# Three projection steps cut in halves between the modulation units, in an eight-core mLSTM/gMLP mixer kernel

## The chip, the cores and the metric

The kernel runs on the 8 cores of one Trainium2 chip, each with its own program and data. The time is the device time of the slowest core in microseconds. Before the change it is 825.3 us, the median of three runs (824.74 to 826.11).

## The reference

One layer of a hybrid backbone on 128 context tokens and 2048 latent tokens of width 1024. What matters here is its start:

```
mod = silu(c) @ w_ada + b_ada            # shift, scale, gate; once for c, once for c_ctx
h = rmsnorm(x, norm_g) * (1 + scale) + shift
q, k, v, o, z_a, g_if, u, v_b, z_b, g_a, g_b = split_cols(h @ w_in)
h_a, Cn, nn_, mn = mlstm_bidir(q, k, v, g_if, ...)     # chunks of 128 tokens, both directions
y_a = sigmoid(o) * h_a * silu(z_a)
y_b = u * spatial_gate(v_b, ...) * silu(z_b)
y = rmsnorm(x + gate * ((sigmoid(g_a) * (y_a @ w_pa) + sigmoid(g_b) * (y_b @ w_pb)) @ w_out), norm_f)
```

Every core owns 256 latent and 16 context tokens (272, TOK) and computes their output. For the scan states it also projects k and v of the other 14 chunks of latent tokens (the remote chunks) and of the context.

## The kernel before

Matrices are 1024 wide: eight tiles K of 128 rows. A product in float32 is made of three passes (PASSES) over parts of both operands in a rounded type: high by low, low by high, high by high. So ScalarE makes the high part of each operand by a copy (`whi`, `hown[0]`), and VectorE the low part by a subtraction (`wlo`, `hown[1]`).

**Modulation.** Its weights come in 16 units of 512 KB (`w_mod`), four to a pair j of tiles. `mod_products(m)` is eight small products of unit m (line 859). After four units VectorE copies the pair's row (`take_rows`, line 1298), TensorE turns it into columns (`turn_rows`, four pairs of small products, line 952), and VectorE makes shift and scale of two tiles (`make_mod`), scales them (`modulate_pair`, line 1318), ScalarE makes their high part (`high_pair`, line 693), VectorE the low part (`low_pair`, line 1325).

**Projection.** The work is a list of steps (STEPS). Steps 0 to 3 are q, then o, z, u and so on. A step gives two blocks of 128 output columns for the 272 own tokens: 2 blocks x 8 tiles x 3 passes = 48 products (line 944, and line 869 for step 0). Its weights are two units of 512 KB, unit 2i and 2i+1, four tiles each; each unit is loaded into a ring of six slots (`load`), split by ScalarE (line 666) and VectorE (line 1260), and given back by the semaphore `w_used`. A unit n is loaded when unit n - 6 is used. The outputs go to the PSUM tiles `blk[0]` and `blk[1]` in turn.

**Sums of squares.** A norm unit u is 0 for the own tokens, 1 for the context chunk, 2 to 8 for pairs of remote chunks. For u of 2 or more the path is: two loads of x by SyncE, `square(u)` on ScalarE (line 671), `tree(u)` on GpSimd (three additions, line 557), `sum_squares(u)` on TensorE (four products of one column, line 967), `mean_square(u)` on VectorE (line 1268), `power(u)` on GpSimd (line 567), `spread(u)` on TensorE (line 976), `scale(u)` on VectorE (line 1282). GpSimd does tree(u), power(u), tree(u + 1), ... in this order. The step after which each sum stands is written in STEP_OF; the square is one step earlier, mean_square one later, spread and scale two later:

```
STEP_OF = [0, 1] + [3 + (u - 2) * 9 // 4 for u in range(2, NU)]    # 0, 1, 3, 5, 7, 9, 12, 14, 16
```

**Order.** Every engine runs its list in order and waits on semaphores. Nothing plans at run time. Each engine's list begins with the front (modulation, step 0) written out by hand, then loops over the steps. In that loop VectorE does, for step i: evacuation of step i - 1, mean_square, the splits of units 2i + 3 and 2i + 4 (`ahead`), scale. SyncE loads, for step i, units 6 + 2i and 7 + 2i, stores the output of step i - 1 (`spill`), and loads x chunks.

Of the kernel before, what the change touches and what calls it, by code (L numbers as in the profile page):

```python
# [14 lines left out]
P = 128  # L15
# [29 lines left out]
RING = 6  # L45
MOD_LATE = 12
UNIT = 1024
PASSES = ((1, 0), (0, 1), (0, 0))
# [9 lines left out]
def make_steps():  # L58
# [76 lines left out]
def build(nc):  # L135
# [35 lines left out]
    with top:  # L171
# [162 lines left out]
        first_sq, first_tree, pair32, pair_hi, pair_ready = (sem(n) for n in ("first_sq", "first_tree", "pair32", "pair_hi", "pair_ready"))  # L334
# [74 lines left out]
        STEP_OF = [0, 1] + [3 + (u - 2) * 9 // 4 for u in range(2, NU)]  # L409
# [32 lines left out]
        def ahead(s):  # L442

            if s.i < FIRST["kv"]:
                return [2 * s.i + 3, 2 * s.i + 4]
# [29 lines left out]
        with nc.Block() as block:  # L475

            @block.sync
            def _(sp):
# [5 lines left out]
                def load_mod(j):  # L484
                    for m in range(PER_PAIR * j, PER_PAIR * (j + 1)):
                        sp.dma_start(w_mod_at(m), w_mod[m]).then_inc(m_loaded[m], 16)  # L486
# [29 lines left out]
                sp.wait_ge(m_used, MOD_UNITS)  # L516
                for i in range(FIRST["kv"]):
                    load(RING + 2 * i)
                    if i:
                        spill(STEPS[i - 1])  # L520
# [142 lines left out]
            def _(act):  # L663
# [25 lines left out]
                def high_pair(j):  # L689

                    act.wait_ge(pair32, j + 1)
                    two = slice(2 * j, 2 * j + 2)
                    nc.scalar.activation(hown[0][:, two, 0:TOK], hown_raw[1][:, two, 0:TOK], ACT.Copy).then_inc(pair_hi, 1)

                def evacuate(s):
                    b = blk[s.p]
# [79 lines left out]
                square(0)  # L776
                act.wait_ge(wif_loaded, 16)
                nc.scalar.activation(few_if[0], wif, ACT.Copy).then_inc(wif_hi, 1)
                high_pair(0)
                high_pair(1)  # L780
                split(0)
                high_pair(2)
                split(1)
                high_pair(3)
                split(2)
                for s in STEPS:
# [44 lines left out]
            def _(pe):  # L831
# [18 lines left out]
                def mod_products(m):  # L850
# [6 lines left out]
                    for k in range(4):  # L857
                        q = 32 * k
                        last = nc.tensor.matmul(blk[1][q:q + 32, j % 2, cols], csil[:, 4 * half + k, :], w_mod_at(m)[:, k * DH:(k + 1) * DH],  # L859
# [3 lines left out]
                def first_products(s, K):  # L863

                    uu, k = K // 4, K % 4
                    n = s.units[uu]
                    for f in range(2):
                        for q, (l, r) in enumerate(PASSES):
                            last = nc.tensor.matmul(blk[s.p][:, f, 0:TOK], w_part(l, n)[:, k * DH + f * P:k * DH + (f + 1) * P],  # L869
                                                    hown[r][:, K, 0:TOK], start=(K == 0 and q == 0), stop=(K == KT - 1 and q == 2))  # L870
                    return last
# [13 lines left out]
                def block_products(s, between):  # L885
# [36 lines left out]
                    else:  # L922
# [24 lines left out]

                def turn_rows(j):

                    pe.wait_ge(rows_taken, j + 1)  # L950
                    for n in range(4):
                        last = nc.tensor.matmul(side[1][:, (4 * j + n) * 2:(4 * j + n + 1) * 2], mod_rows[:, j % 2, n * P:(n + 1) * P],
# [184 lines left out]
                for m in range(3):  # L1137
                    mod_products(m)
                pe.wait_ge(const_loaded, 16)
                sum_squares(0)  # L1140
                mod_products(3)
                mod_products(4)
                turn_rows(0)
                spread(0)
                for m in range(5, 9):
                    mod_products(m)
                turn_rows(1)
                for m in range(9, 13):
                    mod_products(m)
                turn_rows(2)  # L1150
                for m in range(13, MOD_UNITS):
                    mod_products(m)
                q0 = STEPS[0]
                pe.wait_ge(w_split, 1)
                pe.wait_ge(pair_ready, 1)
                first_products(q0, 0)
                turn_rows(3)
                for K in range(1, KT):
                    if K % 2 == 0:
                        pe.wait_ge(pair_ready, K // 2 + 1)  # L1160
                    if K == 4:
                        last.then_inc(w_used, 1)
                        pe.wait_ge(w_split, 2)
                    last = first_products(q0, K)
                last.then_inc(w_used, 1)

                for s in STEPS:
                    i = s.i
                    if i == 2:
                        pe.wait_ge(more_const_loaded, 16)  # L1170
                    if i:
                        block_products(s, SCALED_AT[i])
                    for u in SUMS_AT[i]:
# [63 lines left out]
            def _(dve):  # L1237
# [55 lines left out]
                def take_rows(j):  # L1293
# [4 lines left out]
                    nc.vector.tensor_copy(mod_rows[:, j % 2, :], blk[1][:, j % 2, :]).then_inc(rows_taken, 1)  # L1298

                def make_mod(j):  # L1300
# [3 lines left out]
                    then(nc.vector.tensor_tensor(modT[:, four, :], side[1][:, 8 * j:8 * j + 8].rearrange("p (c r) -> p c r", r=2),  # L1304
# [5 lines left out]
                def modulate_pair(j):  # L1310
# [9 lines left out]
                    last.then_inc(pair32, 1)  # L1320

                def low_pair(j):
                    two = slice(2 * j, 2 * j + 2)
# [601 lines left out]
```

## Time and profile before

| | us |
|---|---|
| median of three runs | 825.3 |
| the profiled execution, whole | 826.5 |
| its slowest core (core 4), first to last instruction | 824.9 |
| the other cores | 822.0 to 824.5 |
| TensorE busy on core 4 | 796.0 |
| VectorE, ScalarE, GpSimd busy | 388.2, 275.1, 76.9 |

The profile shows one execution on the slowest core. PE is TensorE's products, PEld its weight loads, DVE is VectorE, ACT ScalarE, POOL GpSimd, SP SyncE; SPq is a queue that issues transfers. L869 is line 869 of the kernel. A row of the timeline begins with its start and its duration in us. The granted clock is 1.00 at 2.4 GHz and 0.50 at 1.2 GHz.

### The profile page before, as it was taken

To read this page: it belongs to the slowest core of one execution; us is meant where nothing else is said; L and a number is where in the kernel's file an instruction comes from. 1 tells how busy PE (TensorE), PEld (TensorE's weight loads), DVE (VectorE), ACT (ScalarE), POOL (GpSimd) and SP (SyncE) were. 2 spreads that over 40 slices of the span, in tenths; PEclk is the share of its full clock that TensorE was granted. 3 is DMA by queue.
4 is the path that set the end of the run, shared out by engine and by line. 5 is a ranking of instruction groups with operands and counts; after the bars stand their busy time and mean duration, and the time that the engine had idled before them with its cause. 6 is when DMAs were issued, how large, how long until landed. Compare 5 with 4: busy or idle time off the path is not lost.

```text
span 824.9 us, 13165 instructions; the slowest of 8 cores (822.0 to 824.9 us)
## 1 busy us (share of the span) xinstructions
PE 796.0 (96%) x5064; PEld 714.0 (87%) x5064; DVE 388.2 (47%) x657; ACT 275.1 (33%) x403; POOL 76.9 (9%) x74
## 2 busy tenths in 40 slices
PE   3799999999999999999999999999999999999995
PEld 1499999999988888888888888887999999999995
DVE  1665777967631224322522233313354745576763
ACT  1256777686530112110310121111335313232342
POOL 0035543300000000000000000000010000000001
PEclk9699999999999999999999999999999999999997
DMA  8999888657850003100310024300477554445851
GB/s 263 333 254 301 243 213 236 184 170 189 200 168 1 1 1 102 52 1 1 103 49 3 1 81 147 104 0 7 131 219 226 158 156 129 121 121 136 180 166 54
DMA packets 29885, 107.39 MB, mean 130 GB/s; under 512 B 3544, under 2 KB 3800, under 8 KB 28544
## 3 DMA queue, kind: packets, MB, share of 16 engines
q1 hardware_dynamic: 26208, 90.44, 38.6%
q0 software_dynamic: 3328, 14.85, 6.2%
q10 hardware_dynamic: 288, 1.26, 0.6%
q8 instruction: 41, 0.67, 0.3%
q14 instruction: 20, 0.16, 0.1%
HBM read 97.22 MB, written 9.32 MB: 129 GB/s over the span
## 4 chain that ended last, share of the span: by engine, by line
PE 93%; DMA 3%; SPq 2%; DVE 1%; issue 0%; ACT 0%; DVEq 0%; POOL 0%; ACTq 0%; POOLq 0%
PE blk L899 37%; PE blk L944 31%; PE blk L915 8%; PE side L1027 5%; DMA mod_b<-w_mod 2%; PE side L1065 2%; PE side L1063 1%; SPq L486 1%; DMA wlo_raw<-w_units 1%; PE side L1044 1%; PE side L999 1%; PE blk L881 1%; PE blk L869 1%; PE side L1085 1%; PE blk L859 0%
## 5 line engine op out<-in xcount | busy, mean ns | idle before, releaser
L899 PE MATMUL blk<-whi,hrem 128*128 128x512 f32 x896 | 283.1, 392 | 0.0
L899 PEld LDWEIGHTS blk<-whi,hrem 128*128 128x128 f32 x896 | 168.3, 188 | 37.7 <-issue 1.7
L1260 DVE TENSOR_TENSOR wlo<-wlo_raw,whi 128x1024 fp32r<-128x1024 f32 x111 | 140.3, 1283 | 87.2 <-ACT whi L666 84.5
L899 PE MATMUL blk<-wlo,hrem 128*128 128x512 f32 x448 | 174.9, 390 | 0.0
L944 PE MATMUL blk<-hown,whi 128*128 128x272 f32 (+1 forms) x848 | 170.0, 296 | 0.0
L666 ACT ACTIVATE whi<-wlo_raw 128x1024 fp32r<-128x1024 f32 x111 | 114.7, 1052 | 76.9 <-DMA wlo_raw<-w_units 76.8
L944 PEld LDWEIGHTS blk<-hown,whi 128*128 128x128 f32 x848 | 136.6, 188 | 0.1
L944 PE MATMUL blk<-hown,wlo 128*128 128x272 f32 (+1 forms) x424 | 128.1, 302 | 0.0
L1348 DVE SCALAR_TENSOR_TENSOR kslot<-blk,ew,kslot 128x256 fp32r<-128x256 f32 x56 | 27.0, 483 | 214.8 <-ACT vslot L717 214.8
L715 ACT ACTIVATE kslot<-blk,ew 128x256 fp32r<-128x256 f32 x56 | 26.5, 474 | 259.2 <-PE blk L899 244.0
L899 PEld LDWEIGHTS blk<-wlo,hrem 128*128 128x128 f32 x448 | 84.2, 188 | 17.2
L944 PEld LDWEIGHTS blk<-hown,wlo 128*128 128x128 f32 x424 | 79.8, 188 | 3.1 <-issue 2.9
L915 PE MATMUL blk<-whi,hown 128*128 128x256 f32 x384 | 70.2, 282 | 0.0
L915 PEld LDWEIGHTS blk<-whi,hown 128*128 128x128 f32 x384 | 59.5, 188 | 0.1
L915 PE MATMUL blk<-wlo,hown 128*128 128x256 f32 x192 | 53.9, 281 | 0.0
L1027 PEld LDWEIGHTS side<-vslot,kslot 128*128 128x128 f32 x336 | 44.1, 190 | 2.3
L1027 PE MATMUL side<-vslot,kslot 128*128 128x258 f32 x336 | 44.7, 282 | 0.0
L557 POOL TENSOR_TENSOR hrem_raw<-hrem_raw 128x1024 f32<-128x1024 f32 (+2 forms) x21 | 40.6, 1935 | 12.1 <-ACT hrem_raw L671 10.1
L915 PEld LDWEIGHTS blk<-wlo,hown 128*128 128x128 f32 x192 | 36.1, 188 | 0.1
L587 POOL DMA_DIRECT2D state_d<-run_state x4 | 2.2, 542 | 347.0 <-DVE run_state L1413 347.0
L944 PE MATMUL blk<-hown,whi_end 128*128 128x272 f32 x144 | 27.6, 289 | 0.0
L1411 DVE SCALAR_TENSOR_TENSOR run_state<-side,cst,run_state 128x514 f32<-128x514 f32 x28 | 20.9, 746 | 6.8 <-PE side L1027 6.1
(275 smaller groups left out, 953.5 us busy)
## 6 DMA issues: line engine op xcount, KB each, us to landing
wlo_raw<-w_units SPq DMA_DIRECT2D x111, 512.0 KB, 5.0
hrem_raw<-x_rem SPq DMA_DIRECT2D x14, 512.0 KB, 8.2
mod_a<-w_mod SPq DMA_DIRECT2D x12, 512.0 KB, 15.1
own_d<-stage SPq DMA_DIRECT2D x20, 272.0 KB, 6.0
wlo_end_raw<-w_units SPq DMA_DIRECT2D x9, 512.0 KB, 6.3
hrem_raw<-w_gate SPq DMA_DIRECT2D x4, 1024.0 KB, 7.7
run_state<-state POOLq DMA_DIRECT2D x4, 514.0 KB, 6.7
state_d<-run_state POOLq DMA_DIRECT2D x4, 514.0 KB, 6.8
```

Source lines behind the costliest of these rows:

```text
L486: sp.dma_start(w_mod_at(m), w_mod[m]).then_inc(m_loaded[m], 16)
L557: op = nc.gpsimd.tensor_tensor(lower, lower, upper, ALU.add)
L666: nc.scalar.activation(w_part(0, n), w_raw(n), ACT.Copy).then_inc(w_hi, 1)
L715: nc.scalar.activation(kslot[m % SLOTS][0], b[:, c, 0:DH], ACT.Copy, scale=ew[:, 2 * s.g + c, s.j:s.j + 1])
L899: last = nc.tensor.matmul(b[:, c, :], hrem[l][:, 2 * s.g + c, K, :], w_part(r, n)[:, k * 512:(k + 1) * 512], start=(K == 0 and q == 0), st ...
L915: last = nc.tensor.matmul(out, hown[l][:, K, lo:lo + P], w_part(r, n)[:, k * DH:(k + 1) * DH], start=(K == 0 and q == 0), stop=(K == KT - ...
L944: last = nc.tensor.matmul(b[:, f, 0:hi - lo], w_part(l, n)[:, k * DH + f * P:k * DH + (f + 1) * P], src[r][:, K, lo:hi], start=(K == 0 and ...
L1027: last = nc.tensor.matmul(side01[:, a, 0:DV], kslot[m % SLOTS][l][:, a * P:(a + 1) * P], vslot[m % SLOTS][r], start=(c == 0 and q == 0), s ...
L1065: last = nc.tensor.matmul(out, qs[:, d, a, t * P:(t + 1) * P], Sh[h % 2][:, d, a, :], start=False, stop=(a == HT - 1))
L1260: nc.vector.tensor_tensor(w_part(1, n), w_raw(n), w_part(0, n).bitcast(F32), ALU.subtract).then_inc(w_split, 1)
L1348: nc.vector.scalar_tensor_tensor(out=kslot[m % SLOTS][1], in0=b[:, c, 0:DH], scalar=ew[:, 2 * s.g + c, s.j:s.j + 1], in1=kslot[m % SLOTS][ ...
L1411: nc.vector.scalar_tensor_tensor(out=st[:, 0, :, :], in0=side01[:, :, 0:DE], scalar=role[:, 0, 2 * s.g, 0:1], in1=st[:, 0, :, :], op0=ALU. ...
```

## The change

Steps 0, 1 and 2 each take their two units as n and n + 3, so that the first halves of all three use units 0, 1, 2. The first halves are placed between modulation units 10 to 15, the second halves after the fourth turn. Step 2 writes into the PSUM tile `side01`, so the modulation rows move to `side[1]` and `side[2]` and the turned columns to `side[3]`. Four products of 128x128 (`keep_busy`) stand ahead of the first half step, after units 7, 9 and 10. Splits and high and low parts of the own tokens go by tile instead of by pair. SyncE's order of loads changes. STEP_OF becomes 0, 2, 4, 5, 7, 9, 12, 14, 16: the context's sum goes into the middle of step 3 (the code at `if s.i == EARLY`), the first remote pair's from after step 3 to after step 4, the others stay.

```diff
+EARLY = 3
+    for n in range(EARLY):
+        steps[n].units = [n, n + EARLY]
...
+        def block_of(s):
+            return side01 if s.i == 2 else blk[s.p]
+        def mod_bank(j):
+            return side[1 + j % 2]
...
-        STEP_OF = [0, 1] + [3 + (u - 2) * 9 // 4 for u in range(2, NU)]
+        STEP_OF = [0, EARLY - 1, EARLY + 1] + [3 + (u - 2) * 9 // 4 for u in range(3, NU)]
...
             if s.i < FIRST["kv"]:
-                return [2 * s.i + 3, 2 * s.i + 4]
+                return [n for n in (2 * s.i + 3, 2 * s.i + 4) if n >= 2 * EARLY]
...
-                load_mod(2)
+                load_mod(2, 1, 2)
                 load(0)
-                load_mod(3)
+                load_mod(2, 3, 4)
                 load(1)
+                load_mod(3, 1, 2)
                 load(2)
+                load_mod(3, 3, 4)
+                load(3)
+                load(4)
+                load(5)
                 sp.dma_start(x1, x_ctx).then_inc(x_loaded[1], 16)
-                load(3)
+                load(RING)
                 sp.dma_start(cst[:, N_FIRST:], consts[:, N_FIRST:]).then_inc(more_const_loaded, 16)
+                load(RING + 1)
                 load_x(2, 0)
                 load_x(2, 1)
-                load(4)
-                load(5)
                 sp.wait_ge(m_used, MOD_UNITS)
-                for i in range(FIRST["kv"]):
+                for i in range(1, FIRST["kv"]):
...
                     uu, k = K // 4, K % 4
                     n = s.units[uu]
+                    if k == 0:
+                        pe.wait_ge(w_split, n + 1)
+                    pe.wait_ge(tile_ready, K + 1)
...
+                                if s.i == EARLY:
+                                    sum_squares(1)
...
+                def keep_busy(n, bank):
+                    for _ in range(n):
+                        nc.tensor.matmul(bank[:, 0:P], ident, ident, start=True, stop=True)
...
+                mod_products(7)
+                keep_busy(1, blk[0][:, 0, :])
+                mod_products(8)
                 turn_rows(1)
+                mod_products(9)
+                keep_busy(2, blk[0][:, 0, :])
+                mod_products(10)
+                keep_busy(1, blk[0][:, 0, :])
+                first_products(STEPS[0], 0)
+                first_products(STEPS[0], 1)
+                mod_products(11)
+                first_products(STEPS[0], 2)
+                first_products(STEPS[0], 3)
+                mod_products(12)
                 turn_rows(2)
+                mod_products(13)
+                first_products(STEPS[1], 0)
...
+                first_products(STEPS[1], 3)
+                mod_products(14)
+                pe.wait_ge(xhat_done, 1)
+                first_products(STEPS[2], 0)
+                mod_products(15)
+                first_products(STEPS[2], 1)
                 turn_rows(3)
+                first_products(STEPS[2], 2)
+                first_products(STEPS[2], 3)
+                first_products(STEPS[0], 4)
...
+                first_products(STEPS[2], 7)
                 for s in STEPS:
                     i = s.i
-                    if i == 2:
+                    if i == EARLY:
                         pe.wait_ge(more_const_loaded, 16)
-                    if i:
+                    if i >= EARLY:
                         block_products(s, SCALED_AT[i])
+                    if i == EARLY:
+                        pe.wait_ge(*block_read(STEPS[2]))
+                    for u in SUMS_AT[i] if i >= EARLY else []:
...
 # VectorE, the front
+                make_mod(1)
+                split(0)
+                modulate_pair(1)
                 low_pair(1)
                 take_rows(2)
-                split(0)
+                split(1)
                 make_mod(2)
                 modulate_pair(2)
                 low_pair(2)
+                split(2)
                 take_rows(3)
                 make_mod(3)
+                split(3)
                 modulate_pair(3)
-                split(1)
                 low_pair(3)
-                split(2)
+                split(4)
+                split(5)
```

## Rows read from the trace of the kernel before

**Rows 1.** The page: busy time by engine, and a transfer's size and us to landing.
```profile
PE 796.0 (96%) x5064; PEld 714.0 (87%) x5064; DVE 388.2 (47%) x657; ACT 275.1 (33%) x403; POOL 76.9 (9%) x74
...
wlo_raw<-w_units SPq DMA_DIRECT2D x111, 512.0 KB, 5.0
```
**Rows 2.** Waits of TensorE from 48 us to the end: us, times, longest.
```profile
PE blk L944 <- DVE mglo L1391: 1.7, 1, 1.7
```
**Rows 3.** Timeline of TensorE at the front: start, duration, line, tiles, count.
```profile
20.45 1.74 PE L976 MATMUL side<-cst,rcol 128*128 128x128 f32 x6
...
34.13 1.08 PE L859 MATMUL blk<-mod_b,csil 128*32 128x256 f32 x8 [3.89 <-DMA mod_b<-w_mod]
...
39.66 0.60 PE L869 MATMUL blk<-hown,wlo 128*128 128x272 f32 x1
...
41.18 1.29 PE L952 MATMUL side<-cst,mod_rows 128*128 128x2 f32 x8
...
60.92 0.29 PE L944 MATMUL blk<-hown,wlo 128*128 128x272 f32 x1
```
**Rows 4.** Timeline of SyncE: issue of weight unit 0 and of x_ctx.
```profile
12.37 1.90 SPq L482 DMA_DIRECT2D wlo_raw<-w_units  x1
...
22.75 1.09 SPq L509 DMA_DIRECT2D x<-x_ctx  x1
```
**Rows 5.** Transfers of these two issues: size, us from issue to landing.
```profile
wlo_raw<-w_units SPq DMA_DIRECT2D x1, 512.0 KB, 18.3
...
x<-x_ctx SPq DMA_DIRECT2D x1, 512.0 KB, 20.0
```
**Rows 6.** Chain of waits at the front: start, duration, what.
```profile
14.31 19.58 DMA mod_b<-w_mod
```
**Rows 7.** Timeline of ScalarE and VectorE, 39 to 46 us.
```profile
39.45 1.04 ACT L666 ACTIVATE whi<-wlo_raw 128x1024 fp32r<-128x1024 f32 x1
...
40.29 0.68 DVE L1298 COPY mod_rows<-blk 128x512 f32<-128x512 f32 x1
...
43.12 1.13 DVE L1318 TENSOR_SCALAR hown_raw<-hown_raw,modA,modT 128x16 f32<-128x16 f32 x4
...
45.30 0.72 DVE L1325 TENSOR_TENSOR hown<-hown_raw,hown 128x544 fp32r<-128x544 f32 x1
```
**Rows 8.** Timeline of TensorE (sums of pairs 2 and 3) and GpSimd.
```profile
67.19 0.50 PE L967 MATMUL side<-cst,hrem_raw 128*128 128x1 f32 x4
...
80.18 0.50 PE L967 MATMUL side<-cst,hrem_raw 128*128 128x1 f32 x4
...
70.72 1.55 POOL L567 TENSOR_TENSOR rcol<-rcol,neghalf 128x2 f32<-128x2 f32 x1 [5.85 <-DVE rcol L1268]
73.34 6.50 POOL L557 TENSOR_TENSOR hrem_raw<-hrem_raw 128x1024 f32<-128x1024 f32 x3 [1.07 <-ACT hrem_raw L671]
...
120.12 5.58 POOL L557 TENSOR_TENSOR hrem_raw<-hrem_raw 128x1024 f32<-128x1024 f32 x3 [5.74 <-ACT hrem_raw L671]
```
**Rows 9.** Timeline of ScalarE, VectorE and SyncE, 64 to 71 us.
```profile
66.98 1.06 ACT L666 ACTIVATE whi<-wlo_raw 128x1024 fp32r<-128x1024 f32 x1 [4.04 <-DMA wlo_raw<-w_units]
...
68.14 1.23 DVE L1260 TENSOR_TENSOR wlo<-wlo_raw,whi 128x1024 fp32r<-128x1024 f32 x1 [3.88 <-ACT whi L666]
...
70.42 0.15 DVE L1268 TENSOR_SCALAR rcol<-side 128x2 f32<-128x2 f32 x1
...
64.19 0.33 SPq L482 DMA_DIRECT2D wlo_raw<-w_units  x1
```
**Rows 10.** Transfers: the issue at 64.19, and all of 60 to 75 us.
```profile
wlo_raw<-w_units SPq DMA_DIRECT2D x1, 512.0 KB, 8.1
...
wlo_raw<-w_units SPq DMA_DIRECT2D x4, 512.0 KB, 7.5
```
**Rows 11.** Stretches: length, busy us by engine, granted TensorE clock, DMA share, GB/s.
```profile
30.00:34.00 4.00, 0.24 (x4) 0.00 (x0) 2.84 (x5) 1.31 (x2) 0.00 (x0) 0.50 1.01 351
41.80:45.00 3.20, 3.03 (x24) 2.81 (x24) 2.21 (x7) 0.65 (x2) 0.00 (x0) 1.00 0.96 323
```

More of the change, by code:

```diff
@@ L482, in load, with load_mod @@
                     sp.dma_start(w_raw(n), w_units[n]).then_inc(w_loaded[SLOT[n]], 16)
-                def load_mod(j):
-                    for m in range(PER_PAIR * j, PER_PAIR * (j + 1)):
+                def load_mod(j, *which):
+                    for n in which or range(1, PER_PAIR + 1):
+                        m = PER_PAIR * j + n - 1
                         sp.dma_start(w_mod_at(m), w_mod[m]).then_inc(m_loaded[m], 16)
@@ L858, in mod_products @@
                         q = 32 * k
-                        last = nc.tensor.matmul(blk[1][q:q + 32, j % 2, cols], csil[:, 4 * half + k, :], w_mod_at(m)[:, k * DH:(k + 1) * DH],
+                        last = nc.tensor.matmul(mod_bank(j)[q:q + 32, cols], csil[:, 4 * half + k, :], w_mod_at(m)[:, k * DH:(k + 1) * DH],
                                                 start=(half == 0), stop=(half == 1), tile_position=(0, q))
@@ L951, in turn_rows @@
                     for n in range(4):
-                        last = nc.tensor.matmul(side[1][:, (4 * j + n) * 2:(4 * j + n + 1) * 2], mod_rows[:, j % 2, n * P:(n + 1) * P],
+                        last = nc.tensor.matmul(side[3][:, (4 * j + n) * 2:(4 * j + n + 1) * 2], mod_rows[:, j % 2, n * P:(n + 1) * P],
                                                 sum_parts, start=True, stop=True)
@@ L1136, in _ @@
                 pe.wait_ge(c_silu, 1)
-                for m in range(3):
-                    mod_products(m)
+                mod_products(0)
                 pe.wait_ge(const_loaded, 16)
+                mod_products(1)
                 sum_squares(0)
+                mod_products(2)
+                spread(0)
                 mod_products(3)
@@ L1157, in _ @@
-                turn_rows(3)
[L1158 to L1165, printed above, removed]
+                mod_products(5)
+                mod_products(6)
+                mod_products(7)
+                keep_busy(1, blk[0][:, 0, :])
@@ L1303, in make_mod @@
                     dve.wait_ge(mod_turned, j + 1)
-                    then(nc.vector.tensor_tensor(modT[:, four, :], side[1][:, 8 * j:8 * j + 8].rearrange("p (c r) -> p c r", r=2),
+                    then(nc.vector.tensor_tensor(modT[:, four, :], side[3][:, 8 * j:8 * j + 8].rearrange("p (c r) -> p c r", r=2),
                                                  b_ada[:, four].unsqueeze(2).broadcast_to([P, 4, 2]), ALU.add))
@@ L1319, in modulate_pair @@
                                                            modT[:, shift_of(k), r:r + 1], ALU.mult, ALU.add)
-                    last.then_inc(pair32, 1)
+                        last.then_inc(tile32, 1)
                 def low_pair(j):
-                    two = slice(2 * j, 2 * j + 2)
-                    dve.wait_ge(pair_hi, j + 1)
-                    nc.vector.tensor_tensor(hown[1][:, two, 0:TOK], hown_raw[1][:, two, 0:TOK], hown[0][:, two, 0:TOK].bitcast(F32),
-                                            ALU.subtract).then_inc(pair_ready, 1)
+                    for k in (2 * j, 2 * j + 1):
+                        dve.wait_ge(tile_hi, k + 1)
+                        nc.vector.tensor_tensor(hown[1][:, k, 0:TOK], hown_raw[1][:, k, 0:TOK], hown[0][:, k, 0:TOK].bitcast(F32),
+                                                ALU.subtract).then_inc(tile_ready, 1)
                 def low(c):
@@ L1685, in _ @@
                 take_rows(0)
+                scale(0)
                 make_mod(0)
-                scale(0)
                 modulate_pair(0)
+                low_pair(0)
                 take_rows(1)
-                low_pair(0)
-                make_mod(1)
-                modulate_pair(1)
                 then(nc.vector.memset(wif_wide[:, :, :], 0.0))
@@ L1702, in _ @@
                 low_pair(2)
+                split(2)
                 take_rows(3)
                 make_mod(3)
+                split(3)
                 modulate_pair(3)
-                split(1)
                 low_pair(3)
-                split(2)
+                split(4)
+                split(5)
                 for s in STEPS:
@@ L1712, in _ @@
                         evacuate(STEPS[i - 1])
-                    if i == 1:
+                    if i == EARLY:
                         dve.wait_ge(more_const_loaded, 16)
```

57 lines of the change are left out of this document (30 added, 27 removed).

## The prediction, made before the changed kernel ran

> **What bounds the kernel now.** I read the page first. TensorE is busy for 96% of the span [rows 1], and the list of what TensorE waited for, from 48 us to the end, holds hardly more than a wait of 1.7 us near the end [rows 2]. So from 48 us on the time is the sum of TensorE's work, and a change at the front is worth exactly as much earlier as the stream gets past the last place that can hold it. TensorE's timeline of the front comes next [rows 3]: there the engine idles. It waits 3.89 us for modulation unit 12, and starts projection step 0 only at 39.66; step 3 begins at 60.92. Then SyncE's timeline, the times to landing and the chain say what it waits for there [rows 4 to 6]: the loads of 512 KB land one after the other. The 13th of them (weight unit 0) is issued at 12.37 and lands 18.3 us later, at 30.7; the 14th at 33.9; the 20th (x_ctx) at 22.75 + 20.0 = 42.75. That is (42.75 - 33.9) / 6 = 1.48 us each. Last I looked at the side chain that feeds the remote pairs' sums [rows 8, 9], because the diff moves it.
>
> **The front.** The change gives TensorE three half steps (3 x 24 products) to do while it waits for modulation units, and changes the order of the loads. By place in SyncE's queue: before, unit 15 was load 17; now weight units 0, 1 and 2 stand ahead of it, so it is load 19 and lands at 42.75 - 1.48 = 41.3 instead of about 38. That is 3 us later, the price of the change. The order gives 35.4 for unit 12 (load 15), 33.9 for weight unit 1 (load 14), 38.3 for weight unit 2 (load 17). Along TensorE: unit 12 and its turn to 37.4, unit 13 to 38.3, the first half of step 1, 24 products at 0.128 us. That price is (67.19 - 60.92 - 0.14) / 48: step 3 of before, less 0.14 for the two small products of a spread inside it, an estimate at two places of a large product each [rows 3, 8]; it gives 41.4. Weight unit 1 is split by 33.9 + 1.04 + 1.22 + 0.2 = 36.4, in time [rows 7, 9]. Unit 14 to 42.3, a quarter of step 2's first half to 43.1, unit 15 to 44.0, then VectorE's copy of the rows (0.68, beside the next six products) [rows 7] and the four turns (1.0, my estimate from the 1.29 of the row at 41.18, part of it at the low clock): the fourth turn ends at T = 45.6, if TensorE has its full clock. For comparison the fourth turn ended at 42.47 before [rows 3].
>
> The clock is the first unknown. Before, it was at its lower level, 1.2 GHz, from 28 to 41.8 us, and six products took 1.52 us, from 39.66 to 41.18, instead of 0.77 [rows 3, 11]. Staying low to the end would double both early half steps and put T at 51; full all the way gives 45.6. The new order leaves TensorE little to wait for from 30 us on and the clock came back 7.7 us after work resumed at 34.13, so I take low for most of step 0's first half: T = 46.5.
>
> The four filler products are of the kind of the spread (six in 1.74, 0.29 us each) [rows 3] and stand where unit 10 or the split of weight unit 0 is awaited; I cost them at nothing, and at 1.2 us if that cover is gone.
>
> After T, VectorE has the last pair ahead of it: make_mod 0.55, split of unit 3 (1.22; it was load 20 and its ScalarE half is done), modulate 1.13, ScalarE's high part and the low parts (0.72), splits of units 4 and 5 (1.22 each) [rows 7, 9]. So TensorE's second half of step 0 starts at T + 1.9, step 1's, which waits for the split of unit 4, at T + 5.0, then step 2's, and step 3 begins at T + 11.0 = 57.5. The order on VectorE is good here: pieces of 0.36 us by tile, where a whole pair was waited for. Against 60.92 the front gains F = 3.4 us (bounds: 4.3 with T = 45.6, and -1.1 with T = 51).
>
> **Where the gain ends.** The diff moves the sums of pair u = 2 from after step 3 to after step 4, but u = 3 keeps its place after step 5 (the list in STEP_OF). The two are not independent. GpSimd works in order: tree(2), power(2), tree(3). power(2) needs mean_square(2) on VectorE, which needs TensorE's sum. Before, there were two steps between the two sums, 67.19 to 80.18 [rows 8]; now there is one, and the chain does not fit in it. After TensorE's sum of pair 2: 0.5 for the sum, 0.1, 0.3 from mean_square to power, power 1.55, tree 6.50, 0.1 [rows 8, 9] = 9.05 us, while the step between takes 6.3. Step 3 and 4 take 6.27 each, so the sum of pair 3 can start at 57.5 + 12.5 + 9.05 = 79.05 at the earliest. Before it started at 80.18. The gain of 3.4 has shrunk to 1.1, and TensorE has a new wait of about 2.7 us on GpSimd. In general this start is T + 32.55, and it equals 80.18 at T = 47.6.
>
> A second path leads to the same place. mean_square(2) stands on VectorE behind the split of the second unit of the next step and scale(1). Before, this was unit 10: landed at 66.9, ScalarE's start 66.98, mean_square at 70.42, 3.44 us after it [rows 9]. Now, one step later, it is unit 12. SyncE issues unit 12 when the first half of step 3 is used: before 64.19 with step 3 at 60.92 [rows 3, 9], so now 57.5 + 3.3 = 60.8. From issue to landing this load took 8.1 us before, the median of the four in that stretch was 7.5, and over the whole kernel it is 5.0 [rows 1, 10]. With 7.5 it lands at 68.3, mean_square(2) at 71.8, power at 72.1, tree(3) from 73.65 to 80.15, and the sum at 80.25. With 5.0 this path ends at 77.75 and the first one binds; with 8.1 again, at 80.85. A full queue made it 18.3 at the front [rows 5], but with a dozen loads outstanding, where here there are four or five; as the upper end I take 10, which gives 82.75. I take 7.5, the median of the nearest rows. This path is the later one: the sum of pair 3 starts at 80.25 against 80.18. Nothing is left of the front's gain. (Before, tree(3) began at 73.34, released by ScalarE's square of its own two loads [rows 8]; these stand ahead of unit 12 in SyncE's list, so they stay ahead of this path.)
>
> Behind that sum the kernel is as before: pair 4's sum stays after step 7, with two steps in between, the context's scaling, modulation and gates move by one step each with the same instructions, and TensorE waits for none of it. ScalarE and VectorE pay the per-tile operations (4 more small ones each) beside TensorE's half steps. So 0.1 us on the execution profiled, 826.5; it lies 1.2 above the median of the runs shown, 825.3, which I use as the base: **825.4 us**.
>
> One page bears on the length of tree(3). tree took 6.50 us with VectorE's splits beside it and 5.58 where VectorE did little [rows 8]. By the Trainium skill, "SBUF — State Buffer", section "SBUF: two separate sides", GpSimd shares a port pair with VectorE and an operation of VectorE with two SBUF inputs holds it for its whole length; the splits are such. By that rule tree(3) stays at its long form wherever splits fall on it; if they did not, both paths would end 0.9 earlier and the time would be 824.5.
>
> **Rivals.** (A) The loads are quick and the clock is up: unit 12 lands in 5 to 6 us and T is 45.6. Then the first path binds: 45.6 + 32.55 = 78.15, 2.0 earlier, 823.3 us. For it: the backlog of landings before was built by transfers that the new order spreads. Against: 7.5 to 8.1 us in this very stretch. (B) The other side: the new wait of 2.7 to 4 us in front of pair 3's sum lets TensorE's clock fall. Before, it fell to 1.2 GHz around the wait of 3.89 us and was low until 41.8, 7.7 us after work resumed [rows 3, 11]. Low for half of that or all of it, with dense products, costs 1.9 to 3.9: 827.3 to 829.3, say 828.0 us. It decides once the wait is near the 3.9 of that row; against it, that stretch had sparse products around the wait, this one has dense ones. The Trainium skill, "TensorE: Matmul & The Clock Gate", section "HAM oscillation — how this bites in real kernels", says that a wait for data in the midst of products sends the clock down, and that the products behind it start at the low level: by it B is the case, at the same 828.0. (C) The front stays at the low clock: T near 50, sum at 82.5, 2.4 later: 827.7 us. (D) The sums do not bind, as power and tree overlap the step in a way I do not see, and F is kept whole: 821.9 us.
>
> **How the numbers follow.** Forecast 0.50, A 0.20, B 0.15, C 0.08, D 0.07. A difference of 0.2% (1.65 us) is about what can be told from none. Forecast spreads over 823.9 to 826.9 and gives mostly "same"; A gives faster or just the same, D faster, B and C slower. Faster 0.27, same 0.49, slower 0.24. The range reaches into A and B: 822.8 to 828.2.
>
> **What would show it.** Unit 15's products near 43 to 45 us and step 3's first product between 56.5 and 58.5: the front is right. A wait of TensorE in front of the four small products of the sum at the end of step 5, released by tree's last operation on GpSimd, 2.7 us or more: the new bound is right. The start of that sum at 79 to 81.5 against 80.18 is the whole forecast; which path set it shows in whether VectorE's mean_square(2) follows TensorE's sum at once or the split of unit 12. The clock's level behind that wait tells B. Wrong is the forecast if that sum starts before 78.5 or if TensorE waits for anything behind it.

## The result: slower, 829.8 us against 825.5

The changed kernel takes 829.8 us (median of five, 828.68 to 830.12), the kernel before 825.5 beside it (824.74 to 826.11): a ratio of 1.0049, 95% interval [1.0035, 1.0064]. The forecast was no change, 825.4 with a range to 828.2: the measured time lies above that range. In some executions of every version the cores of one die run at a lower clock and the time is 2 to 13% longer; medians and ranges here leave these out. The profiled execution took 829.81 (before 826.5), and the page is that of core 7.

The page of the changed kernel, its first lines:

```profile
span 828.0 us, 13218 instructions; the slowest of 8 cores (824.0 to 828.0 us)
...
PE 799.0 (97%) x5072; PEld 716.1 (86%) x5072; DVE 388.1 (47%) x661; ACT 276.0 (33%) x407; POOL 78.6 (9%) x74
```

On this core TensorE was busy for 795.5 us before and is for 799.0 now, 3.5 us longer, with eight more instructions only, the four fillers (each shows as two records). Time went into slower products, not only into a wait. The view of the cores shows how the eight differ (span, mean granted clock):

```profile
core 4: 824.4 us, clock 0.994
...
core 7: 828.0 us, clock 0.988
```

Core 4 is half a microsecond shorter than before (824.9), core 7 is 6.0 longer (822.0 before). The longest wait of TensorE on core 7 from 24 us to the end, and the only one on a transfer (us in total, times, longest):

```profile
PE side L998 <- POOL hrem_raw L571: 5.9, 1, 5.9
...
PE side L879 <- DMA mod_a<-w_mod: 0.7, 1, 0.7
```

The wait of 3.89 us for modulation unit 12 of [rows 3] is gone here (0.40 of it is left on core 4, below). The first line answers to nothing in [rows 2]: it is the new wait, in front of pair 3's sum. TensorE's timeline has it in place, on core 7 (sums of pairs 2, 3 and 4):

```profile
68.75 0.58 PE L998 MATMUL side<-cst,hrem_raw 128*128 128x1 f32 x4
...
81.39 0.98 PE L998 MATMUL side<-cst,hrem_raw 128*128 128x1 f32 x4 [5.92 <-POOL hrem_raw L571]
...
97.99 0.50 PE L998 MATMUL side<-cst,hrem_raw 128*128 128x1 f32 x4
```

From pair 3's sum to pair 4's, two steps with the same work, it is 16.60 us, where before it was 93.17 - 80.18 = 12.99 (core 4; pair 3's is in [rows 8]). The stretches of core 7 say why (length, busy us of TensorE, its loads, VectorE, ScalarE and GpSimd, granted TensorE clock, DMA share, GB/s):

```profile
77.00:78.00 1.00, 0.00 (x0) 0.00 (x0) 0.82 (x1) 0.59 (x3) 0.86 (x2) 1.00 0.83 193
78.00:81.00 3.00, 0.00 (x0) 0.00 (x0) 2.45 (x3) 2.82 (x2) 2.86 (x2) 0.50 0.87 328
81.00:84.00 3.00, 2.60 (x12) 2.64 (x13) 1.44 (x3) 2.64 (x6) 1.28 (x2) 0.50 0.05 19
84.00:88.30 4.30, 4.30 (x21) 4.30 (x21) 1.02 (x1) 0.00 (x0) 4.16 (x3) 0.51 0.00 0
88.30:92.00 3.70, 3.70 (x31) 3.70 (x31) 2.35 (x2) 0.18 (x1) 1.11 (x2) 1.00 0.57 147
```

The clock falls to 1.2 GHz in the wait, at 78.0, and comes back at 88.3, 7 us after work resumed. While it is low TensorE gets through 21 records in 4.30 us, against 31 in 3.70 behind it. DMA falls idle (SyncE issues nothing between 76.0 and 88.5, as its next load needs a part that the slow step still uses), but TensorE waits for none of its loads afterwards. All eight cores fell around this wait, for 3.4 us on four, 6.8 on three, 10.2 on core 7. On cores 3, 5, 6 and 7 the fall came inside the wait; on cores 0, 1, 2 and 4, with the short falls, only 0.2 to 1.3 us after TensorE had gone on.

**The place is the predicted one.** Core 4 of the changed kernel, the core of the rows of before. Its TensorE (unit 12 and its turn, last turn, step 3, sums of pairs 2, 3, 4):

```profile
34.63 0.64 PE L879 MATMUL side<-mod_b,csil 128*32 128x256 f32 x8 [0.40 <-DMA mod_b<-w_mod]
...
43.69 1.02 PE L983 MATMUL side<-cst,mod_rows 128*128 128x2 f32 x8
...
56.01 0.28 PE L970 MATMUL blk<-hown,wlo 128*128 128x272 f32 x1
...
68.55 0.52 PE L998 MATMUL side<-cst,hrem_raw 128*128 128x1 f32 x4
79.84 0.85 PE L998 MATMUL side<-cst,hrem_raw 128*128 128x1 f32 x4 [4.61 <-POOL hrem_raw L571]
...
84.92 0.61 PE L1007 MATMUL side<-cst,rcol 128*128 128x128 f32 x4
...
91.42 0.61 PE L1007 MATMUL side<-cst,rcol 128*128 128x128 f32 x4
...
94.88 0.50 PE L998 MATMUL side<-cst,hrem_raw 128*128 128x1 f32 x4
```

Step 3 starts 4.9 us earlier than in [rows 3], and pair 3's sum at 79.84 against 80.18 [rows 8]: the gain has gone into the wait of 4.61 in front of it. Over the eight cores, the mean start of pair 3's sum is 80.24 (before 80.15), and that of pair 4's is 95.62 (before 93.15). That is 2.4 us lost between the two. About 0.5 of it is work that changed sides: both spreads, of pairs 2 and 3 (84.92 and 91.42), stand behind the sum of pair 3 now, where before the first, at 76.71, stood ahead of it; it could have been done in the wait and isn't. The rest, 1.9 as a mean, is the clock. The last core past pair 4's sum was core 2 before, at 94.75, and is core 7 now, at 97.99: 3.2 us, and the slowest span grew by 3.1, the profiled time by 3.3. (The median grew by 4.3, as the profiled execution of before lay 1.0 above its own median.)

### The profile page after: what moved, and what is told of

It reads as the page before. It is cut to its first block, busy times and chain, and to the rows that moved or that the text cites. A ratio compares the mean times of both kernels' runs of the same rounds, so it can differ in the third digit from the quotient of the medians.

```text
span 828.0 us, 13218 instructions; the slowest of 8 cores (824.0 to 828.0 us)
## 1 busy us (share of the span) xinstructions
PE 799.0 (97%) x5072; PEld 716.1 (86%) x5072; DVE 388.1 (47%) x661; ACT 276.0 (33%) x407; POOL 78.6 (9%) x74
## 3 DMA queue, kind: packets, MB, share of 16 engines
q1 hardware_dynamic: 26208, 90.44, 35.4%
## 4 chain that ended last, share of the span: by engine, by line
PE 91%; DMA 4%; SPq 1%; POOL 1%; DVE 1%; issue 1%; ACT 1%; DVEq 0%; POOLq 0%; ACTq 0%
PE blk L923 37%; PE blk L970 29%; PE blk L939 8%; PE side L1058 5%; DMA mod_a<-w_mod 2%; PE side L1096 2%; DMA hrem_raw<-x_rem 1%; PE side L1094 1%; PE blk L892 1%; PE side L1075 1%; SPq L497 1%; PE side L1030 1%; PE blk L905 1%; POOL hrem_raw L571 1%; PE side L892 1%
## 5 line engine op out<-in xcount | busy, mean ns | idle before, releaser
L970 PE MATMUL blk<-hown,whi 128*128 128x272 f32 (+1 forms) x800 | 163.1, 299 | 0.0
L970 PEld LDWEIGHTS blk<-hown,whi 128*128 128x128 f32 x800 | 130.9, 191 | 0.1
L970 PE MATMUL blk<-hown,wlo 128*128 128x272 f32 (+1 forms) x400 | 122.3, 306 | 0.0
L970 PEld LDWEIGHTS blk<-hown,wlo 128*128 128x128 f32 x400 | 76.4, 191 | 3.0 <-issue 2.9
L1058 PE MATMUL side<-vslot,kslot 128*128 128x258 f32 x336 | 44.7, 282 | 0.0
L939 PEld LDWEIGHTS blk<-wlo,hown 128*128 128x128 f32 x192 | 36.1, 188 | 0.1
L719 ACT ACTIVATE stage<-blk 128x544 f32<-128x544 f32 x20 | 12.4, 622 | 38.8 <-PE blk L970 38.7
L970 PE MATMUL blk<-hown,whi_end 128*128 128x272 f32 x128 | 24.5, 289 | 0.0
```

Of the source, the lines that this page charges most:

```text
L719: nc.scalar.activation(stage[n % 3], b[:, :, 0:TOK], ACT.Sigmoid).then_inc(stage_act if s.kind in BY_ACT else z_sig, 1)
L939: last = nc.tensor.matmul(out, hown[l][:, K, lo:lo + P], w_part(r, n)[:, k * DH:(k + 1) * DH], start=(K == 0 and q == 0), stop=(K == KT - ...
L970: last = nc.tensor.matmul(b[:, f, 0:hi - lo], w_part(l, n)[:, k * DH + f * P:k * DH + (f + 1) * P], src[r][:, K, lo:hi], start=(K == 0 and ...
L1058: last = nc.tensor.matmul(side01[:, a, 0:DV], kslot[m % SLOTS][l][:, a * P:(a + 1) * P], vslot[m % SLOTS][r], start=(c == 0 and q == 0), s ...
```

## Experiments

The theory after this: (W) moving pair 2's sum to one step ahead of pair 3's makes a wait that eats the front's gain, and the fall of TensorE's clock at that wait is most of the loss. The rivals: (F) the front's new order itself costs something, in transfers or in operations by tile; (L) what is late is the landing of unit 12, not the spacing of the sums.

**The same front without the neighbouring sums.** All sums two steps apart, no other edit.

```diff
-        STEP_OF = [0, EARLY - 1, EARLY + 1] + [3 + (u - 2) * 9 // 4 for u in range(3, NU)]
+        STEP_OF = [0, 2, 4, 6, 8, 10, 12, 14, 16]
```

> The changed kernel with the sums two steps apart everywhere: STEP_OF = 0, 2, 4, 6, 8, 10, 12, 14, 16, so that a whole step more lies between the sums of pair 2 and pair 3; the front is untouched. Theory (the wait of 4 to 6 us in front of pair 3's sum, and the clock that falls in it, eat the front's gain): no wait of TensorE at that sum, the granted clock stays full from 35 us on, and the front's gain is kept; on core 4 step 3 begins 4.9 us earlier than before, so 825.5 - 4.9 = 820.6 us, 819.5 to 822. Rival (the time is lost in the front or in the loads, and the wait only shows it): 825 us or more, with the wait moved to another sum or to a split.

Measured: 823.1 us (822.59 to 823.65), ratio to before 0.9969 [0.9957, 0.998]. No core waits over 1 us at any of these sums, and no clock falls between 36 us and the last 12. So the loss comes with the neighbouring sums, as W has it, and F falls. But the time is neither the 820.6 expected nor within its range to 822. The view of the cores (span, clock):

```profile
core 5: 822.1 us, clock 0.995
core 6: 821.3 us, clock 0.995
core 7: 816.5 us, clock 0.996
```

From the sum of the context (norm unit 1, in the middle of step 3; called pair 1 from here on) to the end it is the same on them, 62.37 to 822.1 on core 5 and 57.89 to 816.5 on core 7, 759.7 and 758.6 us. They differ in the front: on cores 5 and 6 the clock came up only at 35.5 and 34.9 us, on core 7 at 25.5. The length of the products shows it, here the eight of a modulation unit on core 5, then on core 7:

```profile
26.35 1.08 PE L879 MATMUL side<-mod_a,csil 128*32 128x256 f32 x8
...
26.95 0.64 PE L879 MATMUL side<-mod_a,csil 128*32 128x256 f32 x8
```

The granted clock does not: the views show 1.00 on both cores for this stretch, and so the mean clocks above hardly differ. At the front they show a low level only once the clock has been up. So the times at which the clock first came up are taken, here and below, from the first products that ran at the full rate. My 820.6 had one front for all; the time is that of the core with the worst.

**The neighbouring sums in the old front.** The kernel before, with pair 2's sum after step 4 and pair 3's after step 5.

```diff
-        STEP_OF = [0, 1] + [3 + (u - 2) * 9 // 4 for u in range(2, NU)]
+        STEP_OF = [0, 1, 4] + [3 + (u - 2) * 9 // 4 for u in range(3, NU)]
```

> The kernel before with one part of the change alone: pair 2's sum after step 4 instead of step 3 (STEP_OF = 0, 1, 4, 5, 7, ...), the front and the loads as before. Theory (the sums of pairs 2 and 3 one step apart are too close for power and tree): pair 2's sum at 73.6, pair 3's at 73.6 + 9.05 = 82.7 against 80.18, a wait of about 2.6 us on GpSimd; 828 us if the clock stays up, 829 to 831 if it falls in the wait. Rival (the wait comes only because the front is early): 825.5 us and no wait above 0.5 us.

Measured: 830.6 us (829.32 to 831.39), ratio 1.0059 [1.0044, 1.0073]. As expected if the clock falls: the whole loss of the change and more, without its front. The wait is shorter here, 2.16 or 2.17 us on six of the cores, and the clock fell on five, 1, 2, 3, 5 and 7 (spans 825.4 to 828.7), and not on 0, 4 and 6 (822.6 to 823.8). TensorE on core 1, which fell (sums of pairs 2, 3, 4):

```profile
73.44 0.50 PE L967 MATMUL side<-cst,hrem_raw 128*128 128x1 f32 x4
82.77 0.98 PE L967 MATMUL side<-cst,hrem_raw 128*128 128x1 f32 x4 [2.68 <-POOL hrem_raw L557]
99.29 0.50 PE L967 MATMUL side<-cst,hrem_raw 128*128 128x1 f32 x4
```

and on core 4, which did not:

```profile
72.05 0.50 PE L967 MATMUL side<-cst,hrem_raw 128*128 128x1 f32 x4
80.88 0.58 PE L967 MATMUL side<-cst,hrem_raw 128*128 128x1 f32 x4 [2.17 <-POOL hrem_raw L557]
94.39 0.50 PE L967 MATMUL side<-cst,hrem_raw 128*128 128x1 f32 x4
```

The start of pair 3's sum to that of pair 4's: 16.52 us against 13.51. That is the price of the fall, 3.0 us, two cores of one execution side by side. With the sums two steps apart it is 12.99: the other 0.5 is the spread that stands behind the sum instead of ahead of it.

**The wait filled with products.** The changed kernel, with 18 filler products (128 x 128, of the identity) ahead of pair 3's sum, and a wait for VectorE's last use of the PSUM tile that they write.

```diff
+FILL = 18
...
+                    if i == STEP_OF[3]:
+                        pe.wait_ge(mod_made, PAIRS)
+                        keep_busy(FILL, side[3])
```

> The changed kernel with 18 more filler products of 128x128 on TensorE just ahead of pair 3's sum, into side[3], whose columns are free by then. They take 18 x 0.18 = 3.2 us at the full clock, less than the wait of 3.8 to 5.9 us, so the sum comes when it came. Theory (part of the loss is the clock, which falls because TensorE idles there): pair 3's sum stays at 79 to 82 us, the clock stays full behind it, pair 4's sum follows 13.0 us later instead of 15.0 (core 4) to 16.6 (core 7), and the time is 2 to 3.5 us less, 826.3 to 827.8 us. Rival (the clock falls for another reason, or its low stretch costs nothing): 829.8 us.

Measured: 827.2 us (826.23 to 827.91), ratio 1.002 [1.0011, 1.003], 2.6 us less than the changed kernel, as W expects. TensorE on core 7 (fillers, sums of pairs 3 and 4):

```profile
75.57 4.18 PE L978 MATMUL side<-cst 128*128 128x128 f32 x36
81.39 0.58 PE L999 MATMUL side<-cst,hrem_raw 128*128 128x1 f32 x4 [1.65 <-POOL hrem_raw L572]
94.90 0.50 PE L999 MATMUL side<-cst,hrem_raw 128*128 128x1 f32 x4
```

Pair 3's sum starts where it did on this core of the changed kernel, at 81.39, and pair 4's comes 3.1 us sooner, with the same work between them. The clock stayed at 2.4 GHz on seven cores; core 4 fell all the same, with 1.49 us of the wait left (15.0 us between its sums). Products that compute nothing make the kernel faster here; what the rows behind them show changed is the clock. But the time is still 1.7 above the kernel before, so the clock is not the whole loss: 0.5 of these 1.7 is the spread behind the sum, and the rest isn't taken apart. (The fillers took 4.18 us and not the 3.2 expected; on five cores that left 0.2 us of the wait at most.)

**The second path taken away.** The changed kernel, with VectorE's mean_square(2) ahead of the split of unit 12 instead of behind it.

```diff
                     for u in ROOTS_AT[i]:
-                        mean_square(u)
+                        if u != 2:
+                            mean_square(u)
...
-                    for n in ahead(s):
+                    for at, n in enumerate(ahead(s)):
+                        if at == 1 and i == STEP_OF[2]:
+                            mean_square(2)
```

> The changed kernel with VectorE's mean_square(2) moved up, from behind the split of unit 12 and scale(1) to between the splits of units 11 and 12. Theory (the later of the two paths, through the landing of unit 12, sets pair 3's sum): mean_square(2) follows pair 2's sum at once (69.2 on core 4 instead of 71.95), power at 69.5, tree(3) from 71.05 to about 77, pair 3's sum at 77 to 78 instead of 79.8, a wait of 1.5 to 3 us, and 826 to 827.5 us if the clock still falls, 824 to 825 us if the shorter wait lets it stay. Rival (tree(3) is held by the squares of pair 3, or by GpSimd's own queue): pair 3's sum stays at 79.8 and the time at 829.8 us.

Measured: 825.8 us (825.08 to 829.15), ratio 1.0011 [0.9999, 1.0022], 4.0 less than the changed kernel and between the two times expected. TensorE on core 0:

```profile
68.00 0.50 PE L998 MATMUL side<-cst,hrem_raw 128*128 128x1 f32 x4
77.13 0.58 PE L998 MATMUL side<-cst,hrem_raw 128*128 128x1 f32 x4 [2.47 <-POOL hrem_raw L571]
90.63 0.50 PE L998 MATMUL side<-cst,hrem_raw 128*128 128x1 f32 x4
```

The two sums are now 9.1 us apart on every core, and the wait is 2.4. This is the first path of the prediction, alone. In the changed kernel they are 10.5 to 12.6 apart, so there the second path bound: L is right about what set the length of the wait, and W about where it comes from, as it is still there with L's part taken away. Four cores fell (1, 2, 5, 7) and four did not; their spans are 823.7 to 824.8 against 819.4 to 823.9.

**Pair 2's sum one step back.** The changed kernel with pair 2's sum after step 3, so that it is pairs 1 and 2 that are neighbours.

```diff
-        STEP_OF = [0, EARLY - 1, EARLY + 1] + [3 + (u - 2) * 9 // 4 for u in range(3, NU)]
+        STEP_OF = [0, 2, 3] + [3 + (u - 2) * 9 // 4 for u in range(3, NU)]
```

> The changed kernel with pair 2's sum back after step 3 (STEP_OF = 0, 2, 3, 5, 7, ...), so the spacing 3, 5, 7 of before, with the early front. Theory (GpSimd's in-order tree and power need two steps from one sum to the next): now the sums of the context, in the middle of step 3, and of pair 2, at its end, are too close: power(1) ends near 60, tree(2) near 66.5, step 3 near 62 on a core like core 4; a wait of 4 to 4.5 us at pair 2's sum, the clock falls in it on most cores, pair 3's sum at 79 to 82, 826 to 830 us. Rival (only the spacing of pairs 2 and 3 mattered): the front's gain is kept, 821 to 823 us.

Measured: 830.1 us (827.97 to 830.65, three executions), ratio 1.005 [1.0036, 1.0065]. TensorE on core 5 (sums of pairs 1, 2, 3):

```profile
61.83 0.28 PE L998 MATMUL side<-cst,hown_raw 128*128 128x1 f32 x2
...
69.73 0.98 PE L998 MATMUL side<-cst,hrem_raw 128*128 128x1 f32 x4 [4.50 <-POOL hrem_raw L571]
...
85.75 0.50 PE L998 MATMUL side<-cst,hrem_raw 128*128 128x1 f32 x4
```

The wait of 4.3 to 4.5 us stands in front of pair 2's sum now, as expected, all eight cores fall there, and the time is that of the changed kernel. (Pair 3's sum, expected at 79 to 82, came at 80.9 to 81.6 on three cores and at 84.6 to 85.8 on the five that fell for longer.) It is not this pair or that one: two sums on neighbouring steps cost a wait.

**The front's clock.** In the spread version the slow cores were those whose clock came up late at the front. If so, more filler products between the modulation units should help: two of them at four places (units 3, 5, 6, 7), four at the same places, and none at all, the change's own four taken out.

```diff
                 mod_products(4)
                 turn_rows(0)
+                keep_busy(2, blk[0][:, 0, :])
                 mod_products(5)
```

> The kernel with the sums two steps apart (e1_spread) and eight more filler products, two each ahead of modulation units 3, 5, 6 and 7, where TensorE waits for the loads. Theory: the clock is up by 26 us on all cores, step 3 begins at 54.5 to 56 us on all, the slowest core gains up to 4 us: 819.5 to 821.5 us. Rival (the low level on two cores was not for want of products there): 823 us, with one or two cores still low until 35 us.

> As e5_more with four filler products at each of the four places instead of two. Theory: a core that is still low at 1.2 GHz pays 4 x 0.3 us for them in a place where units land 1.5 us apart, so modulation can slip by 1 us, but the clock comes up more surely: 819.5 to 821.5 us, within 1 us of e5_more. Rival: 823 us or more, the fillers delaying the modulation chain on each core.

> The kernel with the sums two steps apart (e1_spread) and without the four filler products. Theory (the clock in the front is what holds the slowest core: two of eight cores of e1_spread ran at 1.2 GHz until 35 us and began step 3 some 4.5 us later than the rest): without fillers more cores stay low for longer, the slowest core begins step 3 at 59 to 62 us, 823.5 to 826 us. Rival (the fillers do nothing for the clock and cost their own time): 823.1 us or a little less.

Measured: two more at each place, 823.6 us, ratio 0.9984 [0.9975, 0.9993]; four, 825.6, ratio 1.0005 [0.9996, 1.0014]; none, 822.2, ratio 0.9962 [0.995, 0.9975]. In all three it was the rival's time that came and the theory missed: the order is the reverse. More fillers do hold the clock: with four at each place no core was low behind 29.8 us. But they are in the way. TensorE on core 3 of that kernel:

```profile
24.10 0.64 PE L879 MATMUL side<-mod_a,csil 128*32 128x256 f32 x8
24.66 1.16 PE L977 MATMUL blk<-cst 128*128 128x128 f32 x8
25.75 0.64 PE L879 MATMUL side<-mod_a,csil 128*32 128x256 f32 x8
26.32 1.16 PE L977 MATMUL blk<-cst 128*128 128x128 f32 x8
27.41 0.64 PE L879 MATMUL side<-mod_a,csil 128*32 128x256 f32 x8
```

Real and filler products follow each other with no gap: in this stretch TensorE has no slack left that a filler could use. Pair 1's sum starts at 59.8 to 63.9 us on the eight cores of this kernel, at 57.9 to 62.4 in the spread one.

**With and without the fillers on one chip, and the spread alone.** The last two versions again beside each other, and beside them the kernel before with nothing but its sums spread (`STEP_OF = [0, 1, 4, 6, 8, 10, 12, 14, 16]`).

> The kernel before with only the list of the sums spread: pair 2's sum after step 4 instead of 3, pairs 3, 4 and 5 after steps 6, 8 and 10 instead of 5, 7 and 9. The old front, two steps between all pairs' sums. Theory I (before had no wait at these sums, so spreading them gives it nothing, and the gain of the spread version of the changed kernel is its front's): 825 to 826 us, within 0.2% of before. Rival theory II (the spread itself is worth something, as the sums of before, two steps apart, were just in time and their trees delayed something behind): below 824 us. From 1 and the spread changed kernel's 823.1 the front's halves are then worth 2.0 to 3 us, against 3.4 predicted for them.

> The changed kernel with its sums spread (after steps 4, 6, 8, 10) and without its four filler products, on one chip beside the version with them. Theory I (the fillers are part of TensorE's path, which is nearly full from 24 us on, and do not keep its clock up): 0.3 to 1.2 us less than with them, 822 to 823 us. Rival theory II (0.8 us less in another job was a difference of chips): equal within 0.2 us.

> The changed kernel with its sums spread and its four filler products kept, for comparison with the version without them on the same chip. Both theories: 822.8 to 823.7 us; the profile has 0 to 2 cores whose clock comes up only after 33 us.

Measured: before with spread sums 825.0 us, ratio 0.9997 [0.9988, 1.0006]; changed, spread, no fillers 821.8 (821.67 to 822.58), 0.9958 [0.9945, 0.9971]; changed, spread, with its fillers 823.1, 0.9972 [0.9961, 0.9983]. So the fillers cost 1.3 us, a little more than expected. Spreading gives the old kernel nothing, so the front alone is worth 3.1 us, or 1.8 with the fillers. The cores without fillers:

```profile
core 3: 820.2 us, clock 0.993
...
core 7: 817.5 us, clock 0.994
```

and with them:

```profile
core 1: 821.0 us, clock 0.995
core 2: 817.7 us, clock 0.994
```

With fillers four cores have their clock at 25.9 to 27.1 us and are at pair 1's sum by 58.4 to 58.9; the other four get it to stay at 33.7 to 36.1 (none to two were expected so late) and are there at 60.8 to 62.1. Without them it comes to stay between 31.2 and 35.2, and the sum at 58.7 to 61.2. Fillers make some cores better and others worse, and the worst counts. The version without fillers and with spread sums is the best seen, 3.5 us under before and 8.0 under the changed kernel, which ran on another chip.

## Why the prediction was wrong

Step by step, on core 4:

- The landings hold: unit 12 was put at 35.4 (34.4 measured), unit 15 at 41.3 (40.7).
- T, the end of the fourth turn, was put at 46.5, or 45.6 with the clock up all the way. It was 44.7, with the clock up from 25.4 us. The choice of a low clock for step 0's first half was wrong for this core, and right for cores 0, 2 and 6, which were low for 3.4 us around 30 us. Step 3 at T + 11.0 was measured at T + 11.3. So F, 3.4 in the sum, was 4.9 on core 4. It moved nothing, for the reason below.
- The first path, 9.05 us from one sum to the next, is 9.1 where it binds (mean_square early). The wait of 2.7 that was drawn from it is 0.5 too long, as the sum of pair 2 itself (0.5) stands between the two and TensorE isn't idle in it: 2.2 by the prediction's own numbers, 2.4 measured.
- The second path bound, as forecast. Here are its members on core 4, on GpSimd and VectorE:

```profile
72.25 1.56 POOL L581 TENSOR_TENSOR rcol<-rcol,neghalf 128x2 f32<-128x2 f32 x1 [4.01 <-DVE rcol L1323]
73.79 5.79 POOL L571 TENSOR_TENSOR hrem_raw<-hrem_raw 128x1024 f32<-128x1024 f32 x3
```

```profile
69.68 1.23 DVE L1315 TENSOR_TENSOR wlo<-wlo_raw,whi 128x1024 fp32r<-128x1024 f32 x1 [2.04 <-ACT whi L680]
70.82 1.22 DVE L1337 TENSOR_TENSOR hown_raw<-x,side 128x1024 f32<-128x1024 f32 x1
71.95 0.15 DVE L1323 TENSOR_SCALAR rcol<-side 128x2 f32<-128x2 f32 x1
```

  mean_square(2) was put at 71.8 and came at 71.95; power 72.1, came at 72.25; tree(3) was to end at 80.15 and ended at 79.58, because it took 5.79 us and not 6.50: one split fell on it, not two or more. The sum was put at 80.25 and came at 79.84, at 80.24 as a mean of the cores. That it came so close is luck in part: unit 12 was issued at 59.27 and not at 60.8, as the front was faster, and took 8.9 us to land and not 7.5, so that 1.5 us less and 1.4 more cancelled. On core 7 unit 12 took 10.5 us to land (core 4: 8.9; I took 7.5, with 10 as the upper end) and the sum came at 81.39.
- **The step that failed is the full clock behind the new wait**: the sum put the clock's cost there at nothing, and rival B at 0.15. The forecast let TensorE run on at full clock behind a wait of 2.7 us or more; the wait was 3.8 to 5.9 us, and the clock fell there on all eight cores. I had written that B decides once the wait is near the 3.9 of [rows 3]. My own numbers gave a wait of 80.25 - (57.5 + 3 x 6.27 + 0.5) = 3.4 us by the second path, which I held to be the later one; I went on with the 2.7 of the first. And I counted the dense products around the wait as a reason against; they did not hold the clock. By its own terms B should have been the likeliest. In price it was about right: 2.6 us were put for it; the fall cost 1.5 to 3.1 us a core (sum to sum, less the 13.5 of cores that kept their clock). On the slowest core it was the 3.1. B's time, 828.0, was too low even so.
- A small term was missing from the sum, 0.5 us: the spread of pair 2 goes behind pair 3's sum with the move, out of the stretch that the wait swallows. I had counted the instructions as the same ones and not on which side of the binding sum they stand.
- The second fault is the metric. I worked on core 4 alone. The time is the slowest of eight, and each core draws its own landing and its own length of the low stretch. The mean span grew by 1.4 us, the slowest by 3.1. That only some cores fall is no comfort: with mean_square early the longest span, 824.8, is that of a fallen core and the shortest, 819.4, of one that kept its clock.
- Rival A needed unit 12 to land in 5 to 6 us, and C a front at the low clock; neither came. D was wrong: the sums bind. "TensorE waits for none of it behind that sum" was right, and there is a cushion besides: the wait of 1.7 for mglo near the end [rows 2], which hangs on a late weight unit, is 0.3 on core 4 now. That is 1.4 of the 2.2 us by which core 4 is shorter behind pair 4's sum (the sum 1.7 later, the span 0.5 shorter); the other 0.8 isn't explained.

The Trainium skill says in "TensorE: Matmul & The Clock Gate", section "HAM oscillation — how this bites in real kernels", that a wait for data among products sends the clock down and that the products behind it start at the low level. The traces agree on the fall: all 16 waits of 3.8 to 5.9 us in two kernels (the changed one, and pair 2's sum one step back) brought the low level. They agree on the start in nine cases; in the other seven the first products behind the wait still ran at the full level, and the fall came 0.2 to 1.3 us later.

The Trainium skill, "SBUF — State Buffer", section "SBUF: two separate sides", says that of a VectorE operation with two inputs in SBUF and a GpSimd operation that reads SBUF the one that starts first holds the port pair that they share for its whole length, and the other waits. The version with mean_square early agrees. On its core 0 two splits fall on tree(3) right at its start: tree takes 6.29 us (5.79 above, with one split) and the two splits 5.20 together, instead of 1.23 each.

## What to carry to other kernels

When an operation is moved one step later, look at the chain that feeds the next of its kind: two sums that were two steps apart are one apart now, and a chain of 9 us doesn't fit a step of 6.3. Then price the wait by what it does to the clock, not by its length, and on the slowest core, not on the one in the page. A gain ahead of a place that holds the stream is worth nothing until that place is moved: here one list of step numbers turned +4.3 us into -2.2, and with the fillers taken out it was -3.5.

## What the runs showed of the hardware

- A wait of only 2.2 to 2.4 us in the midst of dense products brought TensorE from 2.4 to 1.2 GHz on about half of the cores: with mean_square early (2.4 us) on 1, 2, 5 and 7 but not on 0, 3, 4 and 6, all with the same instructions; in the old front with neighbouring sums on cores 2, 5 and 7 but not on 0, 4 and 6, with waits of 2.16 or 2.17 us on all six. What decides it between cores isn't settled by these runs.
- The low level outlasts the wait: on core 7 of the changed kernel it went on for 6.9 us after products were dense again.
- Small products keep the clock: 18 fillers of 128 x 128, which filled 4.18 us of the wait, held it at full on seven of eight cores, on core 7 though 1.65 us of the wait were left; on core 4, with 1.49 left, it fell.
- One load at one place of the same instruction list takes each core its own time: unit 12 took 8.9 us from issue to landing on core 4 and 10.5 on core 7, in one execution.
